# Output weights staged and split inside the last attention pair, partly on GpSimd, and an out-projection that begins ahead of the last tile's turn

## The edit

Chunks 3 to 6 of `w_out` get buffers of their own, in memory that lies unused until the experts; chunk 7 goes through staging buffer 1 once GpSimd has taken the second difference. ScalarE rounds chunks 0 to 6 before the last tile's exponentials and chunk 7 after them. GpSimd takes the differences of chunks 0 to 3, VectorE those of 4 to 7, spread over the last pair. The last pair's convolution output is placed ahead of the last tile's norm, and its scales are turned between the last tile's transposes and its weighing; tiles 0 and 1 are rounded and their differences taken inside the last pair. TensorE turns the convolution rows (`turn_u`) early, has more filler products (`idle_products`) there, and starts the out-projection of tile 0 before it turns the last attention tile. The reload of `x` waits for the last tile's weighing and no longer for its turn.

```diff
--- before.py
+++ after.py
@@ -232,7 +232,7 @@
         projecting = ExitStack()
-        alloc(projecting, "eh_first", [P, GU * D])
+        w_out_in = alloc(projecting, "eh_first", [P, GU, D])
...
@@ -368,6 +369,15 @@
...
         PRIOR = CHUNKS + KC
+        LAST_OUT = KC - 1
+
+        def w_out_buf(c):
+
+            return w_out_in[:, c - WB, :] if WB <= c < LAST_OUT else w_raw[c % WB][:, :]
+
+        def w_raw_loads(b):
+
+            return arrived_in(CHUNKS + b) + 16 * (b == LAST_OUT % WB)
         def piece_buf(q):
@@ -377,7 +387,7 @@
         def piece_arrived(j, q):
-            prior = arrived_in(max(m for m in range(PRIOR) if m % WB == piece_buf(q))) if q < WB else 0
+            prior = w_raw_loads(piece_buf(q)) if q < WB else 0
...
         def piece_no(j, q):
@@ -455,15 +465,23 @@
...
-            for c in range(KC):
+            def load_w_out(c, arrived):
+                sp.dma_start(w_out_buf(c), w_out[0, c * P:(c + 1) * P, :]).then_inc(arrived, 16)
+
+            for c in range(WB):
                 sp.wait_ge(w_lo_ready, CHUNKS + c - WB + 1)
-                sp.dma_start(w_raw[c % WB][:, :], w_out[0, c * P:(c + 1) * P, :]).then_inc(w_arrived[c % WB], 16)
+                load_w_out(c, w_arrived[c])
+            sp.wait_ge(run_done, NB * CHUNKS)
+            for c in range(WB, LAST_OUT):
+                load_w_out(c, w_out_arrived[c - WB])
+            sp.wait_ge(w_out_lo_ready, LAST_OUT % WB + 1)
+            load_w_out(LAST_OUT, w_arrived[LAST_OUT % WB])
...
             sp.wait_ge(conv_ready, 2 * CC)
-            sp.wait_ge(atT_ready, TILES)
+            sp.wait_ge(pv_done, TILES)
             def load_x_again(t, k):
...
@@ -596,10 +614,22 @@
...
             pool.tensor_tensor(s_r[:, :], s_ms[:, :], exponent[0:NH, 0:NS], ALU.pow).then_inc(s_r_ready, 1)
-            with pool.Fori(0, CC) as i:
+            with pool.Fori(0, CC - 1) as i:
...
+
+            def w_out_lo(lo, hi):
+
+                for c in range(lo, hi):
+                    pool.wait_ge(w_hi_ready, CHUNKS + c + 1)
+                    pool.tensor_tensor(w_ol[:, c, :], w_out_buf(c), w_oh[:, c, :].bitcast(F32), ALU.subtract).then_inc(w_out_lo_ready, 1)
+
+            w_out_lo(0, AC // 2)
+            at_power(TILES - 2)
+            w_out_lo(AC // 2, AC)
+            conv_power(CC - 1)
+            at_power(TILES - 1)
...
@@ -804,17 +834,20 @@
...
                 for c in range(lo, hi):
-                    act.wait_ge(w_arrived[c % WB], arrived_in(CHUNKS + c))
-                    act.copy(w_oh[:, c, :], w_raw[c % WB][:, :]).then_inc(w_hi_ready, 1)
+                    if WB <= c < LAST_OUT:
+                        act.wait_ge(w_out_arrived[c - WB], 16)
+                    else:
+                        act.wait_ge(w_arrived[c % WB], arrived_in(CHUNKS + c) if c < WB else w_raw_loads(c % WB))
+                    act.copy(w_oh[:, c, :], w_out_buf(c)).then_inc(w_hi_ready, 1)
...
             probs_out(TILES - 2, 0)
+            w_out_hi(0, LAST_OUT)
             exps(TILES - 1, 1)
-            w_out_hi(0, 3)
+            w_out_hi(LAST_OUT, KC)
             probs_out(TILES - 1, 1)
-            w_out_hi(3, 6)
             def stage(t, k):
...
@@ -833,9 +866,8 @@
...
             act.wait_ge(conv_ready, 2 * CC)
-            act.wait_ge(atT_ready, TILES)
             stage(0, 0)
-            w_out_hi(6, KC)
+            act.wait_ge(pv_done, TILES)
...
             def w_piece_hi(j, q, at):
@@ -844,6 +876,7 @@
...
+            act.wait_ge(atT_ready, TILES)
...
@@ -949,8 +982,10 @@
...
                 for c in part or range(chunks):
-                    if first_chunk is not None:
-                        pe.wait_ge(w_lo_ready, first_chunk + c + 1)
+                    if first_chunk is not None and c < AC:
+                        pe.wait_ge(w_out_lo_ready, c + 1)
+                    elif first_chunk is not None:
+                        pe.wait_ge(w_lo_ready, first_chunk + 2 * (c - AC + 1))
...
@@ -1048,7 +1083,7 @@
...
-            def weigh(t, k):
+            def weigh(t, k, between=None):
...
@@ -1061,6 +1096,8 @@
...
                     pe.wait_ge(atT_ready, t)
+                if between:
+                    between()
...
@@ -1086,11 +1123,19 @@
...
-            def conv_scales(i, t1):
+            def turn_u():
+
+                pe.wait_ge(run_out, NB * CHUNKS)
+                pe.wait_ge(at_ms_ready, TILES - 1)
+                for c in range(CC):
+                    mm = pe.transpose(bank[0:2 + NS, 7, c * P:(c + 1) * P], u_last[:, c, :], ident[:, :])
+                mm.then_inc(u_turned, 1)
+
+            def conv_scales(i, t1, last=False):
...
                 for t in range(ALLT):
-                    out = bank[:, t // 4, (t % 4) * P:(t % 4 + 1) * P] if t < TILES else bank[:, 2, P:2 * P]
+                    out = bank[:, t // 4, (t % 4) * P:(t % 4 + 1) * P] if t < TILES else bank[:, 5 if last else 2, P:2 * P]
...
@@ -1100,17 +1145,14 @@
...
                 if last:
-                    pe.wait_ge(run_out, NB * CHUNKS)
-                    idle_products(9, 7)
+                    turn_u()
+                    idle_products(20, 6)
                     turn_attention(t0)
+                    idle_products(4, 6)
...
                     pe.wait_ge(cms_ready, i + 1)
-                    weigh(t0 + 1, 1)
-                    pe.wait_ge(pT_ready, t0 * 4 + 8)
-                    conv_scales(i, t0 + 1)
-                    idle_products(6, 7)
-                    turn_attention(t0 + 1)
+                    weigh(t0 + 1, 1, lambda: conv_scales(i, t0 + 1, True))
...
@@ -1141,10 +1183,6 @@
...
             pair(CC - 1, True)
-            for c in range(CC):
-                mm = pe.transpose(bank[0:2 + NS, 3, c * P:(c + 1) * P], u_last[:, c, :], ident[:, :])
-            mm.then_inc(u_turned, 1)
             def project_out(t, k, halves=range(2), part=range(KC)):
...
@@ -1185,8 +1223,6 @@
...
-            pe.wait_ge(u_rows_ready, 1)
-            pe.wait_ge(w_r_ready, 1)
             def tiles_out(t, k):
...
@@ -1194,8 +1230,11 @@
...
-            idle_products(5, 7)
             project_out(0, 0)
+            turn_attention(TILES - 1)
+            pe.wait_ge(atT_ready, TILES)
+            pe.wait_ge(u_rows_ready, 1)
+            pe.wait_ge(w_r_ready, 1)
...
@@ -1472,12 +1511,12 @@
...
-            def conv_out(i):
+            def conv_out(i, tail=2):
...
                                          in1=zT[:, 0:SEQ].rearrange("p (b t) -> p b t", b=2), op0=ALU.mult, op1=ALU.mult).then_inc(conv_ready, 1)
-                dve.scalar_tensor_tensor(out=at[:, SEQ:NT], in0=bank[:, 2, 2 * P - NS:2 * P], scalar=cw[:, 3:4], in1=zT[:, SEQ:NT],
+                dve.scalar_tensor_tensor(out=at[:, SEQ:NT], in0=bank[:, tail, 2 * P - NS:2 * P], scalar=cw[:, 3:4], in1=zT[:, SEQ:NT],
...
             def pair(i):
@@ -1503,6 +1542,11 @@
...
+            def mix_lo(t, k):
+                n = rows_of(t)
+                dve.wait_ge(mix_hi_ready, t + 1)
+                dve.tensor_tensor(mix_l[k][:, :, 0:n], mixedT[:, :, cols(t)], mix_h[k][:, :, 0:n].bitcast(F32), ALU.subtract).then_inc(mix_staged, 1)
             def last_pair(i):
...
@@ -1511,12 +1555,19 @@
...
                 gated(i)
+                w_out_lo(AC, AC + 1)
...
                 attention_out(t0)
-                w_out_lo(0, 3)
+                w_out_lo(AC + 1, AC + 2)
                 spread_rstd(i)
+                dve.wait_ge(u_turned, 1)
+                dve.wait_ge(kvs_stored, 32)
+                dve.tensor_copy(u_rows[:, :], bank[0:2 + NS, 7, :]).then_inc(u_rows_ready, 1)
+                conv_out(i, 5)
+                w_out_lo(AC + 2, KC)
+                mix_lo(0, 0)
                 norm_heads(t0 + 1, 1)
-                conv_out(i)
+                mix_lo(1, 1)
...
@@ -1525,7 +1576,7 @@
...
                     dve.wait_ge(w_hi_ready, CHUNKS + c + 1)
-                    dve.tensor_tensor(w_ol[:, c, :], w_raw[c % WB][:, :], w_oh[:, c, :].bitcast(F32), ALU.subtract).then_inc(w_lo_ready, 1)
+                    dve.tensor_tensor(w_ol[:, c, :], w_out_buf(c), w_oh[:, c, :].bitcast(F32), ALU.subtract).then_inc(w_lo_ready, 2)
...
@@ -1538,19 +1589,10 @@
...
             last_pair(CC - 1)
-            dve.wait_ge(u_turned, 1)
-            dve.wait_ge(kvs_stored, 32)
-            dve.tensor_copy(u_rows[:, :], bank[0:2 + NS, 3, :]).then_inc(u_rows_ready, 1)
...
-
-            def mix_lo(t, k):
-                n = rows_of(t)
-                dve.wait_ge(mix_hi_ready, t + 1)
-                dve.tensor_tensor(mix_l[k][:, :, 0:n], mixedT[:, :, cols(t)], mix_h[k][:, :, 0:n].bitcast(F32), ALU.subtract).then_inc(mix_staged, 1)
             def x2_sum(t, k):
...
@@ -1582,9 +1624,6 @@
...
-            mix_lo(0, 0)
-            w_out_lo(3, KC)
-            mix_lo(1, 1)
...
             def w_piece_lo(j, q, at):
```

(1 more changed line is left out.)

## What the kernel has to compute

```python
xn = rmsnorm(x, norm1_g)
proj = xn @ w_in                       # q | k | v | B | C | h
attn = banded_window_attention(q, k, v, sinks)          # window of 128
z, new_u = causal_short_conv(gate_c * h, u_hist, conv_w)
conv_out = gate_b * z
mixed = jnp.concatenate([group_rmsnorm(attn, attn_out_g, N_HEADS),
                         group_rmsnorm(conv_out, conv_out_g, CONV_GROUPS)], axis=-1)
x = x + mixed @ w_out                  # (1032, 1024) @ (1024, 1024)
xn2 = rmsnorm(x, norm2_g).reshape(n * t, D_MODEL)
x = x + hierarchical_moe(xn2, w_group, b_group, w_fine, b_fine, w_gate, w_up, w_down).reshape(n, t, D_MODEL)
```

## Baseline

| | |
|---|---|
| time, median of 3 runs | 814.73 us (812.33 to 825.16) |
| profiled execution | 815.45 us |
| its span | 813.7 us |
| granted TensorE clock, mean | 0.948 |
| TensorE matmuls | 722.9 us, 89% |
| VectorE | 451.7 us, 56% |
| ScalarE | 311.9 us, 38% |
| GpSimd | 152.8 us, 19% |

### Its profile

One profiled execution on the slowest core, in us unless ns is written; L12 is line 12 of the kernel. 1 busy time (PEld: TensorE's weight loads), 2 busy tenths in 40 slices (PEclk: granted clock), 3 DMA queues, 4 the chain that ended last, 5 costly groups with the idle time before them and its releaser, 6 DMA issues. The chain is left out here.

```text
span 813.7 us, 13806 instructions
## 1 busy us (share of the span) xinstructions
PE 722.9 (89%) x4154; PEld 632.2 (78%) x4155; DVE 451.7 (56%) x663; ACT 311.9 (38%) x536; POOL 152.8 (19%) x188
## 2 busy tenths in 40 slices
PE   3899999799999999688999997789999999999940
PEld 2899996798898898676888866667778878777830
DVE  4521133844753925753532367658696676886415
ACT  5432221331433243332322213146675565665314
POOL 1130000020020020110000000113343333343323
PEclk9999999999999999758999997899999999999975
DMA  8612030100100100028453220358999779888238
GB/s 278 142 44 62 2 111 27 37 16 27 53 27 1 52 26 0 1 77 286 142 195 129 103 106 4 104 184 264 300 321 284 231 226 287 306 258 236 53 94 348
DMA packets 62090, 110.74 MB, mean 136 GB/s; under 512 B 21331, under 2 KB 37987, under 8 KB 62037
## 3 DMA queue, kind: packets, MB, share of 16 engines
q1 hardware_dynamic: 54420, 93.32, 33.5%
q0 software_dynamic: 7632, 16.93, 9.8%
HBM read 95.15 MB, written 27.00 MB: 150 GB/s over the span
## 5 line engine op out<-in xcount | busy, mean ns | idle before, releaser
L955 PE MATMUL banks<-b_xTh,b_wl 128*128 128x344 f32 x432 | 141.8, 328 | 5.3 <-DVE b_xTl L1315 4.9
L955 PE MATMUL banks<-b_xTh,b_wh 128*128 128x344 f32 x432 | 139.2, 322 | 0.0
L955 PE MATMUL banks<-b_xTl,b_wh 128*128 128x344 f32 x432 | 139.2, 322 | 0.0
L955 PE MATMUL banks<-b_eh,b_xgl 128*128 (+1 forms) x208 | 85.3, 410 | 6.5 <-DVE b_el L1593 5.0
L955 PEld LDWEIGHTS banks<-b_xTh,b_wl 128*128 128x128 f32 x432 | 82.3, 190 | 8.6 <-issue 8.0
L955 PE MATMUL banks<-b_eh,b_xgh 128*128 (+1 forms) x208 | 82.9, 399 | 0.0
L955 PE MATMUL banks<-b_el,b_xgh 128*128 (+1 forms) x208 | 82.9, 398 | 0.0
L955 PEld LDWEIGHTS banks<-b_xTl,b_wh 128*128 128x128 f32 x432 | 82.3, 191 | 0.0
L955 PEld LDWEIGHTS banks<-b_xTh,b_wh 128*128 128x128 f32 x432 | 82.2, 190 | 0.0
L635 POOL DMA_INDIRECT sum_rows<-b_mixedT,b_sum_i x25 | 47.1, 1884 | 137.5 <-DVE b_mixedT L1788 118.5
L709 ACT COPY b_hcb<-banks 128x344 f32<-128x344 f32 x36 | 16.0, 445 | 141.7 <-PE banks L955 141.7
(11 more groups left out here) (297 smaller groups left out, 1385.7 us busy)
## 6 DMA issues: line engine op xcount, KB each, us to landing
b_w_raw<-in_w_gate_dram SPq DMA_DIRECT2D x32, 512.0 KB, 6.9
b_w_raw<-in_w_up_dram SPq DMA_DIRECT2D x16, 512.0 KB, 7.9
b_junk<-in_w_up_dram SPq DMA_DIRECT2D x16, 512.0 KB, 5.8
b_gf<-in_w_down_dram SPq DMA_DIRECT2D x16, 512.0 KB, 5.7
b_mixedT<-in_w_down_dram SPq DMA_DIRECT2D x16, 512.0 KB, 7.1
b_w_raw<-in_w_in_dram SPq DMA_DIRECT2D x14, 512.0 KB, 3.7
b_w_raw<-in_w_out_dram SPq DMA_DIRECT2D x8, 512.0 KB, 3.3
b_x<-in_x_prompt_dram SPq DMA_DIRECT2D x8, 512.0 KB, 3.4
```

The source lines that it names most:

```text
L955: mm = pe.matmul(out, lhs[:, c, 0:n], rhs(c), start=c == 0 and x == 0, stop=c == chunks - 1 and x == 2)
```

## Forecast, written ahead of the run

TensorE was taken as short of work in the last attention pair and first out-projection. An earlier start (13 us) plus a shorter product (4.5) less 1.5 back gave 16; less 2 for disturbance, 14 us: 800.5 us, range 796.5 to 806.

## On the chip

Faster: a run takes 0.62% less time than it did.

The changed kernel takes 812.02 us (median of 12 runs, 806.09 to 814.12) against 816.01 us for the kernel before (12 runs, 811.29 to 825.16): a ratio of 0.9938, interval 0.9909 to 0.9966, or about 5 us less (the medians differ by 4.0). I had forecast 800.5 us, 796.5 to 806. The profiled execution took 814.12 us with a span of 812.4 us, against a span of 813.7 us before.

What follows compares the result with a forecast made beforehand.

Steps and rivals of the forecast that it cites:

- the 14 us: Whole kernel: forecast gain, 13 + 4.5 - 1.5 = 16 us less 2 us taken off, so about 800.5 us.
- Where TensorE was short of work: Last attention pair (busy 10.23 of 11 us at clock 0.50) and first tile's out-projection, which starts late and waits for weight chunks.
- I take off 2 us for VectorE slowed beside GpSimd and for a late convolution power behind GpSimd's differences: Last attention pair: allowance of 2 us for both disturbances, lowering the gain from 16 to 14 us.
- The late convolution power: Last attention pair: convolution power delayed behind GpSimd's differences, covered by part of the 2 us taken off.
- The start 13 us earlier: First tile's out-projection: starts near 353 us instead of 366.07, 13 us earlier.
- the 7 us of the forecast: From convolution power's end to out-projection: spreading, turn, convolution output, two weight differences and the tile's own difference add about 7 us.
- I expect nearly full clock: Last attention pair: filler products cover most of the gap, taking about 2 us off the convolution means.
- The product without its waits: First tile's out-projection: takes 11.8 instead of 16.3 us without waiting for weight chunks, 4.5 us less.
- the last tile's turn: Behind the first out-projection: the turn, its copy and the router weights stand open, 1.5 us back.
- Carrying to the end: Behind the first tile's sum at 382.38 us: TensorE is busy without a gap, so the gain should carry to the end.

## Afterwards

### Why the prediction was wrong

**Main cause.** GpSimd and VectorE shut each other out while GpSimd took its four differences, and VectorE was the chain of that stretch. The stretch runs from VectorE's first work in the last attention pair (it copies the turned rows of tile 5) to the squares of the last convolution chunk. Three waits in it, of 2.0, 2.0 and 1.6 us, made it 23.4 us long instead of 17.8. With GpSimd's differences replaced by plain copies on ScalarE the 5.6 us vanished, and with all eight differences on VectorE they vanished too. With the copies, the out-projection began 30.6 us after the pair's first work instead of 38.3 and 36.1 us in two profiles of the changed kernel, and the kernel took 0.9861 of the time before (0.9793 to 0.9929) instead of 0.9938 (0.9909 to 0.9966). These intervals just overlap, so the 5.6 us are shown in the stage and likely in the time.

**Where the 14 us went.** The stage, counted from that first work to the sum of the second tile (tile 1), fell from 71.7 to 63.7 us: 8.0 us of the 14 forecast. Of the missing 6, 3.6 are the exclusion, which cost 5.6 us where 2 were allowed, and about 2 are a clock that was half at the convolution means. The whole kernel gained about 5 us, so some 3 us more are missing outside the stage, and their cause is open.

**Where TensorE was short of work.** Right. The stage had room, and the early out-projection used it: with one line undone, so that TensorE turns the last attention tile ahead of the first out-projection, the stage took 68.5 us instead of 63.7. In the whole time that was 814.6 against 812.8 us, which is not clear of the noise.

**The failed step: "I take off 2 us for VectorE slowed beside GpSimd and for a late convolution power behind GpSimd's differences".** I priced GpSimd's difference (2.5 to 4 us; it took 2.34 to 3.33) as if what mattered was when it ends, and took the disturbance of VectorE for a slight slowing. It is a wait for the whole of the other engine's instruction: a VectorE instruction of eight elements a partition took 2.21 us instead of 0.23, because a difference of 128x1024 was under way on GpSimd. Each such wait lay on the chain from the convolution's taps to the last softmax's exponentials, and to the convolution means. The disturbance measured 5.6 us. The late convolution power did not come about: GpSimd had been idle for 7.65 us when it began.

**The start 13 us earlier.** Right without GpSimd's part: with the copies on ScalarE the first product came 13.0 us earlier than before the change, counted from the pair's first work, and from the end of the convolution power to the first product it took the 7 us of the forecast. In the changed kernel it came 5.2 us earlier in one profile and 7.5 in the other. The first is 13.0 less 5.6 us for the exclusion and 2.2 us for the clock, 1.8 of them in the convolution means (3.97 for 2.14 us).

**"I expect nearly full clock".** Wrong by 1.6 to 2.2 us of the stage. The granted clock was 0.69 from 353 to 368 us in the first profile. In the second the means ran at full clock, but the first tile's product began at 0.62, and in the kernel with copies at 0.66.

**The product without its waits, and the last tile's turn.** Forecast were 4.5 us less and 1.5 us back, 3.0 together. From the first product to the second tile's sum it is 25.3 us instead of 28.1, 2.8 us, where the product ran at full clock; in the changed kernel's second profile and in the kernel with copies, where it began at the lower clock, it is 26.9 us, a gain of 1.2. The turn with its copy and the router weights cost 2.1 us. That the stage of the kernel with copies gained 14.1 us, and 14 were forecast, is therefore luck: 13.0 and 1.1 us, where the forecast had 16 less 2.

**Carrying to the end.** Right behind the stage: from the second tile's sum to the end it is 419.6 us before and 417.7 to 419.1 us in the seven other profiles. Ahead of the stage it was not looked at, and there the profiled executions differ most: the last pair begins at 322.4 to 329.6 us in eight profiles, though all do the same work up to there, and in the changed kernel's two profiles at 329.5. The granted clock shows it, 0.83 in stretches where the kernel before has 1.00. The stage gained 8.0 and 8.6 us in two profiles and the whole kernel about 5 (0.9938) and 3 us (0.9961), so some 3 to 5 us of the stage's gain are missing from the time. The medians, each less the stage of one profile, say the same: 744.3 us are left before the change, 748.3 and 749.8 in the changed kernel, and 745.0 to 747.7 in the five variants. Whether this is the chance of the clock in each run or belongs to the change is not settled.

**Giving back what GpSimd took.** With all eight differences on VectorE the stage took 61.8 us, less than with GpSimd's help (63.7 and 63.0), although 4.9 us of work came to the busier engine and one chunk's load came late by it.

The Trainium skill bears on this in "SBUF — State Buffer", section "Who interferes with whom": VectorE and GpSimd share a pair of ports as an exclusive lock, taken for a whole instruction by whichever issues first, when VectorE's instruction has two inputs in SBUF and GpSimd's reads SBUF, or when VectorE's runs in a two-port mode. The traces agree: the second tap and `b_nm` (the negated row maxima) have two inputs in SBUF and waited, and GpSimd's first difference waited for the first tap. The instruction of eight elements a partition has a single input and waited too (2.21 us); whether it ran in a two-port mode no trace shows. By contrast, the reduction (2.29 us) and the masking, which reads its scores from PSUM (2.35 us for two), ran beside GpSimd's differences and powers at their old length.

### What to carry to other kernels

Before work is moved to an idle GpSimd, list the VectorE instructions that run at the same time and on the chain; each with two inputs in SBUF, and the small single-input one seen here, may wait for one whole GpSimd instruction, however small it is itself. So large GpSimd instructions belong beside reductions and reads of PSUM, as these ran undisturbed here, or in stretches where VectorE waits. And a clock forecast belongs to the whole stage: what full clock gave the means, its fall took from the product behind them. When two traces are compared, start the count at the first instruction of the changed stage: here 7 us ahead of it would have hidden a gain of 8.

### What the runs showed of the hardware

- VectorE and GpSimd took turns to within 0.05 us: VectorE's instruction of eight elements a partition ended at 339.83 us and GpSimd's difference at 339.79; the next such pair at 349.74 and 349.71.
- It works the other way as well. GpSimd's first difference was issued at 333.51, waited for VectorE's tap (to 334.26) and took 2.99 instead of 2.35 us. Its power of the last tile takes 2.54 us instead of 1.64 where it is issued beside VectorE's `b_mix_l`, a difference of two arrays in SBUF; it did so in all seven profiles with that order.
- A difference of 128x1024 takes 2.35 us on GpSimd and 1.22 us on VectorE.
- The same kernel on the same inputs had its convolution means at 3.97 us in one profile and 2.14 us in the next, and its first out-projection products at a granted clock of 1.00 in the one and 0.62 in the other: the half clock falls in different places, and the stage differed by only 0.7 us (63.7 and 63.0).
